# Two accumulators, one on VectorE and one on GpSimd, for the softmax sums of the forgetting heads

## The chip, the core and the metric

The kernel runs on one core of a Trainium2 chip. The metric is the device time of one execution in microseconds (us); a kernel's time is the median of its runs. Five engines with instruction queues of their own matter here: TensorE (PE, its weight loads shown apart as PEld), VectorE (DVE), ScalarE (ACT), GpSimd (POOL) and SyncE (SP, which issues DMAs). They run side by side and wait for each other on semaphores; each works through its queue strictly in order.

## The reference, cut to what matters

One layer of a streaming encoder: a projection, two kinds of attention over a prompt of 2048 tokens, a small cached attention for eight decode streams, a gated merge and an output projection. The change touches only the forgetting attention of the prompt:

```python
s = jnp.einsum('bqhd,bkhd->bhqk', q, kf) * SCALE
s = s + jnp.swapaxes(c, 1, 2)[..., :, None] - ck[:, :, None, :]   # cumulative log-forget
s = jnp.where(kpos[None, :] <= qp[:, None], s, NEG_INF)           # causal
p = jax.nn.softmax(s, axis=-1)
return jnp.einsum('bhqk,bkhd->bqhd', p, vf)
```

For each query the softmax needs the sum of the exponentials over all keys up to the query itself. There are 8 forgetting heads of width 64. The other kind, differential attention, takes the difference of two softmaxes and is not touched.

## The kernel before

The program has three stages: the projections with the decode attention mixed in (until about 1330 us), the prompt attention (`prompt_attention`, about 1330 to 2200 us) and the merge.

The prompt attention works on eight pairs of maps, `f` = 0 to 7. Even `f` are pairs of forgetting heads, odd `f` differential heads. The queries of a pair are cut into four blocks of 512 (`Q` = 0 to 3, block number `b` = 4 f + Q). For a block there are two passes:

- Pass A (`A_UNITS`) finds the constant that is subtracted before the exponential. PE writes scores into `sa` (two buffers), DVE takes the row maximum (`a_nmax`, line 1955; for differential heads it first adds a bias, line 1952), and for differential heads ACT takes exponentials and their sum (line 1891). PE may write into a buffer of `sa` again when DVE (forgetting) or ACT (differential) is through with it. Pass A runs ahead of pass B by about nine units, so while a forgetting pair is in pass B, pass A is at the later blocks of that pair and then at the differential pair behind it.
- Pass B (`B_UNITS`) goes over key tiles of 128 keys: `kt` = 0 to 4 Q + 3. For each tile, a unit `u`, PE makes the transposed scores `sb` (lines 2086, 2087), ACT writes the exponentials into a slot of `e` (line 1924; six slots, each 128 keys x 2 maps x 512 queries), and PE multiplies them with the values (`product`, line 2111). The last four tiles of a block lie on the causal edge: POOL zeroes the upper triangle of one 128 x 128 square per map (line 1843, called the mask below), and fewer queries are valid, so the tile is 1024, 768, 512 and 256 columns wide.

The sums of the exponentials over the 128 keys of a tile are not taken tile by tile. DVE adds the tiles of a block elementwise into `run` (event `"R"`): the first add takes tiles 0 and 1 straight from `e` (line 2024), and each later tile is added to `run` (line 2027). At the end of the block PE multiplies a matrix of ones with `run` (event `"SUM"`, line 2136), which gives the sums over keys. `run` has two buffers, used by turns. ACT then takes logarithm, copy and reciprocal of the sums (lines 1874 to 1877), copies the block's product out of PSUM (line 1883), and POOL divides with one Newton step (event `"O"`, lines 1826 to 1832).

The order of all this is written out once, in `events()`, and each engine goes over the same list and does its own part. In the step of unit `u` the list holds: scores and exponential of `u`; `("R", u - 2)`; one or two pass A units; for odd `u` the products of units `u - 3` and `u - 2`. Where `u - 2` is the last unit of a block, `("SUM", b)` stands between the two products. So on DVE the last add of a block stands behind the maxima of the step before, and on PE `SUM` stands behind the scores of the two first units of the next block:

```python
            elif ev[0] == "SUM":
                b = ev[1]
                ...
                pe.wait_ge(e_added, n_added[b_last[b] + 1])
```

ACT may overwrite a slot of `e` when the unit six before has been multiplied and added. Between these events stand the steps `("F", b, n)`, which turn the maxima of pass A into a row of constants: small DVE operations (lines 1961 to 1992), a transpose on PE (line 2143), and four DMAs issued by POOL (line 1851), which POOL issues after waiting for DVE's line 1992.

Of the kernel before, what the change touches and what calls it, by code (L numbers as in the profile page):

```python
# [25 lines left out]
P = 128  # L26
# [1455 lines left out]
def prompt_attention(nc, d, keep, link):  # L1482
# [12 lines left out]
    with ExitStack() as space:  # L1495
        s.ctx = space
        with ExitStack() as small:
            s.ctx = small
            with ExitStack() as early:
                lam_prod = Scope(nc, early, "a_", keep).sb("lam_prod", [P, 2, HD])  # L1500
            nmax, total = s.sb("nmax", [P, 2, 2, 8]), s.sb("total", [P, 2, 2, 8])
            nm, gap, log_sum, const = (s.sb(n, [P, 2, 8]) for n in ("nm", "gap", "log_sum", "const"))
            scaled_sum = s.sb("scaled_sum", [P, 2, 8])
            c_hi, c_lo = s.sb("c_hi", [8, P], F32R), s.sb("c_lo", [8, P], F32R)
            ident, ident16 = s.sb("ident", [P, P]), s.sb("ident16", [P, P], BF16)
            lam_in, lam = s.sb("lam_in", [P, 4, HD]), s.sb("lam", [P, 8])
            causal = s.sb("causal", [P, 1, P], BF16)
            v = [s.sb("v0", [P, PROMPT_TILES, P])]
            link["v0"] = v[0]
            run = s.sb("run", [P, 2, MAPS, QUERIES])  # L1510
            ones = s.sb("ones", [P, HD])
            o_raw, o_inv = s.sb("o_raw", [P, QUERIES]), s.sb("o_inv", [P, QUERIES])
# [24 lines left out]
    a_biased, b_biased = s.sem("a_biased"), s.sem("b_biased")  # L1537
    e_masked, e_added, ones_made = s.sem("e_masked"), s.sem("e_added"), s.sem("ones_made")
# [21 lines left out]
    n_added = list(itertools.accumulate([0] + [not is_diff(b) and kt > 0 for b, kt in B_UNITS]))  # L1560
# [237 lines left out]
    def gpsimd(pool, events):  # L1798
        for ev in events:
# [19 lines left out]
            elif ev[0] == "O" and not is_diff(ev[1]):  # L1819
# [13 lines left out]
                pool.wait_ge(o_divided, n_total[b + 1])  # L1833
            elif ev[0] == "E" and on_edge(*B_UNITS[ev[1]]):
# [20 lines left out]
    def scalar(act, events):  # L1855
        for ev in events:
# [52 lines left out]
            elif ev[0] == "E":  # L1909
                u = ev[1]  # L1910
                cols = valid(u)
                for m in range(MAPS):
                    if in_band(*B_UNITS[u]):
                        act.wait_ge(b_biased, 2 * n_band[u] + m + 1)
                    else:
                        act.wait_ge(b_scored, 2 * u + m + 1)
                    if m == 0 and u >= E_SLOTS:

                        if is_diff(B_UNITS[u - E_SLOTS][0]):
                            act.wait_ge(w_made, n_diff[u - E_SLOTS + 1])  # L1920
                        else:
                            act.wait_ge(multiplied, u - E_SLOTS + 1)
                            act.wait_ge(e_added, n_added[u - E_SLOTS + (2 if B_UNITS[u - E_SLOTS][1] == 0 else 1)])
                    nc.scalar.activation(e[:, u % E_SLOTS, m, cols], sb_[m][:, cols], ACT.Exp).then_inc(e_made, 1)  # L1924

    def vector(dve, events):
        for ev in events:
# [82 lines left out]
            elif ev[0] == "R" and not is_diff(B_UNITS[ev[1]][0]) and B_UNITS[ev[1]][1] > 0:  # L2010
                u = ev[1]
                b, kt = B_UNITS[u]
                cols, n = valid(u), n_total[b] % 2
                now, sum_ = e[:, u % E_SLOTS, :, cols], run[:, n, :, cols]
# [3 lines left out]
                if kt == 1:  # L2018
                    if n_total[b] >= 2:
                        dve.wait_ge(totalled, n_total[b] - 1)  # L2020
                    before = e[:, (u - 1) % E_SLOTS]
                    if cols.start:
                        nc.vector.tensor_copy(run[:, n, :, 0:cols.start], before[:, :, 0:cols.start])
                    nc.vector.tensor_tensor(sum_, before[:, :, cols], now, ALU.add).then_inc(e_added, 1)
                else:
                    dve.wait_ge(e_added, n_added[u])
# [9 lines left out]
    def tensor(pe, events):  # L2036
# [78 lines left out]
        for ev in events:  # L2115
# [13 lines left out]
            elif ev[0] == "SUM":  # L2129
                b = ev[1]  # L2130
                n = n_total[b] % 2
# [3 lines left out]
                for m in range(MAPS):  # L2135
                    last = nc.tensor.matmul(cT[m * HD:(m + 1) * HD, :], ones[:], run[:, n, m, :], start=True, stop=True)
# [144 lines left out]
```

## Time and profile before

| | |
|---|---|
| median of 3 runs | 2607.64 us (2605.27 to 2612.8) |
| the profiled execution, its own time | 2605.0 us |
| its span in the profile | 2603.2 us |
| PE busy | 2478.4 us, 95% |
| DVE busy | 1374.3 us, 53% |
| ACT busy | 942.9 us, 36% |
| POOL busy | 386.0 us, 15% |

Times in the trace count from the start of the span. The share of busy time is an average over three stages that are limited by different things; the prompt attention is about a third of the span, and the forgetting pairs are half of that, four stretches of about 110 us. A matmul's end is modelled, so a busy PE is not a PE at its peak. In a timeline, the number in brackets is how long the engine had stood idle ahead of the instruction, and what ended it.

### The profile page before, as it was taken

To read this page: it belongs to the slowest core of one execution; us is meant where nothing else is said; L and a number is where in the kernel's file an instruction comes from. 1 tells how busy PE (TensorE), PEld (TensorE's weight loads), DVE (VectorE), ACT (ScalarE), POOL (GpSimd) and SP (SyncE) were. 2 spreads that over 40 slices of the span, in tenths; PEclk is the share of its full clock that TensorE was granted. 3 is DMA by queue.
4 is the path that set the end of the run, shared out by engine and by line. 5 is a ranking of instruction groups with operands and counts; after the bars stand their busy time and mean duration, and the time that the engine had idled before them with its cause. 6 is when DMAs were issued, how large, how long until landed. Compare 5 with 4: busy or idle time off the path is not lost.

```text
span 2603.2 us, 35097 instructions
## 1 busy us (share of the span) xinstructions
PE 2478.4 (95%) x13569; PEld 1977.2 (76%) x13569; DVE 1374.3 (53%) x2227; ACT 942.9 (36%) x1869; POOL 386.0 (15%) x398
## 2 busy tenths in 40 slices
PE   7999999999999999999988899899899989999998
PEld 5788888789999999999855565565565556888897
DVE  5311123315443333542368888788788786655553
ACT  4123331112222222111136645654664666322221
POOL 0100001121100000112352113103212242000000
PEclk9999999999999999999989999999999999999999
DMA  5688888958987666888560523235054023544432
GB/s 153 161 223 207 202 210 206 209 138 243 244 237 226 207 215 181 233 206 175 145 158 9 126 50 89 55 77 130 5 131 107 28 83 108 181 133 130 143 118 89
DMA packets 583892, 388.65 MB, mean 149 GB/s; under 512 B 318672, under 2 KB 538776, under 8 KB 577416
## 3 DMA queue, kind: packets, MB, share of 16 engines
q1 hardware_dynamic: 574592, 367.80, 53.8%
q0 software_dynamic: 9136, 18.63, 2.1%
q8 instruction: 107, 1.75, 0.3%
q14 instruction: 57, 0.47, 0.1%
HBM read 284.83 MB, written 134.79 MB: 161 GB/s over the span
## 4 chain that ended last, share of the span: by engine, by line
PE 75%; DVE 6%; SPq 5%; ACT 5%; issue 4%; DMA 3%; POOL 1%; DVEq 0%; ACTq 0%; POOLq 0%
PE p_acc L876 13%; PE p_acc L881 12%; PE p_acc L880 12%; PE a_op L2111 5%; PE a_sb L2086 4%; PE a_sb L2087 3%; PE a_op L2108 3%; PE a_sa L2064 2%; PE a_sa L2067 2%; PE e_U L1428 2%; PE e_U L1430 2%; PE e_U L1429 2%; ACT a_e L1924 2%; DVE a_nmax L1955 2%; PE a_sa L2065 2%
## 5 line engine op out<-in xcount | busy, mean ns | idle before, releaser
L876 PE MATMUL p_acc<-p_h_hi,p_w_hi 128*128 128x384 f32 (+1 forms) x1960 | 716.1, 365 | 11.9 <-DVE p_ev L586 5.5
L881 PE MATMUL p_acc<-p_h_hi,p_w_lo 128*128 128x384 f32 (+1 forms) x1920 | 688.0, 358 | 0.0
L880 PE MATMUL p_acc<-p_h_lo,p_w_hi 128*128 128x384 f32 (+1 forms) x1920 | 687.8, 358 | 0.0
L1955 DVE TENSOR_REDUCE a_nmax<-a_sa 128x1 f32<-128x1024 f32 (+7 forms) x384 | 347.2, 911 | 125.0 <-PE a_sa L2069 45.1
L1924 ACT ACTIVATE a_e<-a_sb 128x512 f32<-128x512 f32 (+3 forms) x640 | 310.4, 533 | 278.5 <-PE a_sb L2087 183.8
L876 PEld LDWEIGHTS p_acc<-p_h_hi,p_w_hi 128*128 128x128 f32 x1960 | 370.8, 189 | 52.7 <-issue 12.8
L881 PEld LDWEIGHTS p_acc<-p_h_hi,p_w_lo 128*128 128x128 f32 x1920 | 362.1, 189 | 30.4
L880 PEld LDWEIGHTS p_acc<-p_h_lo,p_w_hi 128*128 128x128 f32 x1920 | 362.6, 189 | 29.0
L692 DVE TENSOR_TENSOR p_w_lo<-p_raw,p_w_hi 128x1024 fp32r<-128x1024 f32 x96 | 125.6, 1308 | 368.8 <-ACT p_w_hi L619 368.7
L2086 PE MATMUL a_sb<-a_q,a_k 128*128 128x512 f32 (+2 forms) x640 | 276.5, 436 | 20.6 <-ACT a_e L1924 18.1
L2087 PE MATMUL a_sb<-a_q,a_k 68*128 68x512 f32 (+2 forms) x640 | 237.1, 374 | 0.0
L619 ACT CAST p_w_hi<-p_raw 128x1024 fp32r<-128x1024 f32 x98 | 102.4, 1045 | 337.8 <-DMA p_raw<-in_w_in 253.4
L599 POOL TENSOR_SCALAR p_ev_hi<-p_ev 128x896 fp32r<-128x896 f32 (+1 forms) x32 | 35.6, 1113 | 1164.3 <-DVE p_ev L586 910.5
L2086 PEld LDWEIGHTS a_sb<-a_q,a_k 128*128 128x128 f32 x640 | 124.0, 194 | 107.6 <-ACT a_e L1924 52.4
L1891 ACT ACTIVATE a_sa<-a_sa,a_nmax 128x1024 f32<-128x1024 f32 (+4 forms) x192 | 162.3, 846 | 51.8 <-DVE a_nmax L1955 50.7
L2064 PE MATMUL a_sa<-a_k,a_q 128*128 128x512 f32 (+4 forms) x320 | 131.5, 413 | 41.3 <-ACT a_sa L1891 41.2
L2111 PE MATMUL a_op<-a_e,a_v 128*64 128x512 f32 (+3 forms) x640 | 145.9, 570 | 3.6 <-issue 3.6
L2108 PE MATMUL a_op<-a_w,a_v 128*128 128x512 f32 (+3 forms) x320 | 147.1, 541 | 1.3 <-ACT a_o_raw L1883 0.8
L2087 PEld LDWEIGHTS a_sb<-a_q,a_k 68*128 68x128 f32 x640 | 124.2, 194 | 23.1 <-issue 10.1
L574 ACT ACTIVATE p_ev<-p_acc 128x384 f32<-128x384 f32 (+1 forms) x80 | 42.8, 534 | 271.9 <-PE p_acc L881 271.8
L2064 PEld LDWEIGHTS a_sa<-a_k,a_q 128*128 128x128 f32 x320 | 61.7, 193 | 100.4 <-ACT a_sa L1891 76.9
L2027 DVE TENSOR_TENSOR a_run<-a_run,a_e 128x1024 f32<-128x1024 f32 (+3 forms) x128 | 137.2, 1072 | 0.6
(233 smaller groups left out, 3475.6 us busy)
## 6 DMA issues: line engine op xcount, KB each, us to landing
p_raw<-in_w_in SPq DMA_DIRECT2D x98, 512.0 KB, 5.7
s_k_raw<-scratch_kS SPq DMA_DIRECT2D x64, 512.0 KB, 6.9
scratch_kS<-in_cache_fox_k SPq DMA_DIRECT2D x32, 512.0 KB, 6.6
scratch_kS<-in_cache_diff_k SPq DMA_DIRECT2D x32, 512.0 KB, 6.4
s_v_raw<-in_cache_fox_v SPq DMA_DIRECT2D x8, 2048.0 KB, 11.0
s_v_raw<-in_cache_diff_v SPq DMA_DIRECT2D x8, 2048.0 KB, 10.0
a_q<-scratch_q_hi SPq DMA_DIRECT2D x32, 512.0 KB, 13.3
a_k<-scratch_k_hi SPq DMA_DIRECT2D x32, 512.0 KB, 15.2
```

Source lines behind the costliest of these rows:

```text
L876: nc.tensor.matmul(acc[a % 2][:, 0:n], hi, h_hi[p][:, k, at:at + n], start=(k == 0), stop=False)
L880: nc.tensor.matmul(acc[a % 2][:, 0:n], hi, h_lo[p][:, k, at:at + n], start=False, stop=False)
L881: last = nc.tensor.matmul(acc[a % 2][:, 0:n], lo, h_hi[p][:, k, at:at + n], start=False, stop=(k == DK - 1))
L1891: nc.scalar.activation(scores_of(ev[1]), scores_of(ev[1]), ACT.Exp, bias=nmax[:, b % 2, c, col:col + 1], accum_out=total[:, b % 2, c, col: ...
L1924: nc.scalar.activation(e[:, u % E_SLOTS, m, cols], sb_[m][:, cols], ACT.Exp).then_inc(e_made, 1)
L1955: nc.vector.tensor_reduce(nmax[:, b % 2, c, col:col + 1], scores_of(ev[1]), axes, ALU.max, negate=True).then_inc(a_maxed, 1)
L2027: nc.vector.tensor_tensor(sum_, sum_, now, ALU.add).then_inc(e_added, 1)
L2064: nc.tensor.matmul(out, q1[z][m][:, qs], k1[z][m][:, k0:k0 + wide], start=True, stop=False)
L2086: nc.tensor.matmul(out, k1[z][m][:, ks], q1[z][m][:, qs], start=True, stop=False)
L2087: nc.tensor.matmul(out, k2[z][m][0:ROW_C + 2, ks], q2[z][m][0:ROW_C + 2, qs], start=False, stop=True).then_inc(b_scored, 1)
L2108: last = nc.tensor.matmul(op[:, cols], v[z][:, kt, :], w[:, u % W_SLOTS, cols], start=(kt == 0), stop=final)
L2111: last = nc.tensor.matmul(op[m * HD:(m + 1) * HD, cols], v[z][:, kt, m * HD:(m + 1) * HD], e[:, u % E_SLOTS, m, cols], start=(kt == 0), st ...
```

## The change

In the blocks with `Q` > 0 of the forgetting pairs, the tiles are summed in two accumulators, `run` (DVE) and `run_p` (POOL), each with a single buffer. DVE adds tiles 0 and 1 as before, then the even tiles from 4 on. POOL adds the odd tiles 3 to 4 Q + 1, its first add taking tiles 2 and 3 straight from `e`. When DVE comes to the last tile (4 Q + 3), it first adds `run_p` to `run` over the whole width (the join), waits for that on its own semaphore, and then adds the last tile. Blocks with `Q` = 0 stay on DVE. ACT's wait for a slot of `e` is for whichever engine adds the tile that lay in it. DVE's first add of a block now waits for `SUM` of the block before, since `run` has one buffer.

```diff
-            run = s.sb("run", [P, 2, MAPS, QUERIES])
+            run, run_p = (s.sb(n, [P, MAPS, QUERIES]) for n in ("run", "run_p"))
...
-    n_added = list(itertools.accumulate([0] + [not is_diff(b) and kt > 0 for b, kt in B_UNITS]))
+    by_pool = lambda b, kt: not is_diff(b) and b % BLOCKS > 0 and kt % 2 == 1 and 3 <= kt <= 4 * (b % BLOCKS) + 1
+    held = lambda b, kt: kt == 0 or kt == 2 and b % BLOCKS > 0
+    joins = lambda b, kt: b % BLOCKS > 0 and kt == 4 * (b % BLOCKS) + 3
+
+    def dve_adds(b, kt):
+
+        if is_diff(b) or held(b, kt) or by_pool(b, kt):
+            return 0
+        return 2 if joins(b, kt) else 1
+
+    n_added = list(itertools.accumulate([0] + [dve_adds(b, kt) for b, kt in B_UNITS]))
+    n_pooled = list(itertools.accumulate([0] + [by_pool(b, kt) for b, kt in B_UNITS]))
...
+            elif ev[0] == "R" and by_pool(*B_UNITS[ev[1]]):
+                u = ev[1]
+                b, kt = B_UNITS[u]
+                cols = valid(u)
+                now, sum_ = e[:, u % E_SLOTS, :, cols], run_p[:, :, cols]
+                pool.wait_ge(e_made, 2 * u + 2)
+                if on_edge(b, kt):
+                    pool.wait_ge(e_masked, n_edge[u + 1])
+                if kt == 3:
+                    if n_added[b_first[b]]:
+                        pool.wait_ge(e_added, n_added[b_first[b]])
+                    nc.gpsimd.tensor_tensor(sum_, e[:, (u - 1) % E_SLOTS, :, cols], now, ALU.add).then_inc(p_added, 1)
+                else:
+                    pool.wait_ge(p_added, n_pooled[u])
+                    nc.gpsimd.tensor_tensor(sum_, sum_, now, ALU.add).then_inc(p_added, 1)
...
-                            act.wait_ge(e_added, n_added[u - E_SLOTS + (2 if B_UNITS[u - E_SLOTS][1] == 0 else 1)])
+                            reader = u - E_SLOTS + (1 if held(*B_UNITS[u - E_SLOTS]) else 0)
+                            if by_pool(*B_UNITS[reader]):
+                                act.wait_ge(p_added, n_pooled[reader + 1])
+                            else:
+                                act.wait_ge(e_added, n_added[reader + 1])
...
                 if kt == 1:
-                    if n_total[b] >= 2:
-                        dve.wait_ge(totalled, n_total[b] - 1)
+                    if n_total[b]:
+                        dve.wait_ge(totalled, n_total[b])
...
                 else:
-                    dve.wait_ge(e_added, n_added[u])
+                    before = n_added[u]
+                    dve.wait_ge(e_added, before)
+                    if joins(b, kt):
+                        dve.wait_ge(p_added, n_pooled[u])
+                        nc.vector.tensor_tensor(run[:], run[:], run_p[:], ALU.add).then_inc(e_added, 1)
+                        dve.wait_ge(e_added, before + 1)
                     nc.vector.tensor_tensor(sum_, sum_, now, ALU.add).then_inc(e_added, 1)
...
-                    last = nc.tensor.matmul(cT[m * HD:(m + 1) * HD, :], ones[:], run[:, n, m, :], start=True, stop=True)
+                    last = nc.tensor.matmul(cT[m * HD:(m + 1) * HD, :], ones[:], run[:, m, :], start=True, stop=True)
```

## Rows read from the trace of the kernel before

**Rows 1.** The page: busy us by engine, and the chain that ended last.

```profile
PE 2478.4 (95%) x13569; PEld 1977.2 (76%) x13569; DVE 1374.3 (53%) x2227; ACT 942.9 (36%) x1869; POOL 386.0 (15%) x398
...
PE 75%; DVE 6%; SPq 5%; ACT 5%; issue 4%; DMA 3%; POOL 1%; DVEq 0%; ACTq 0%; POOLq 0%
```

**Rows 2.** Busy time by stretch, one forgetting pair: us, PE, PEld, DVE, ACT, POOL.

```profile
1549.60:1660.00 110.40, 100.69 (x445) 55.96 (x444) 89.52 (x120) 65.87 (x149) 35.41 (x41) 0.98 0.35 79
```

**Rows 3.** Waits in that stretch: us in total, times, longest.

```profile
PE a_sa L2064 <- ACT a_sa L1891: 7.0, 9, 1.6
...
ACT a_sa L1891 <- DVE a_nmax L1955: 10.7, 11, 2.4
```

**Rows 4.** The chain, 1320 to 2260 us, longest pieces: start, us, what.

```profile
1371.87 1.22 DVE a_run L2027
...
1805.98 1.22 DVE a_run L2027
```

**Rows 5.** Groups on DVE, 1330 to 2204 us, by shape: count, busy us, mean ns.

```profile
L2027 DVE TENSOR_TENSOR a_run<-a_run,a_e 128x1024 f32<-128x1024 f32 x84 | 108.3, 1289 | 0.6
...
L2027 DVE TENSOR_TENSOR a_run<-a_run,a_e 128x768 f32<-128x768 f32 x12 | 11.4, 949 | 0.0
```

**Rows 6.** Timeline at the end of block 9 (Q = 1): start, us, engine, line.

```profile
1573.36 1.22 DVE L1955 TENSOR_REDUCE a_nmax<-a_sa 128x1 f32<-128x1024 f32 x1
...
1574.49 0.42 DVE L2027 TENSOR_TENSOR a_run<-a_run,a_e 128x256 f32<-128x256 f32 x1
...
1575.02 0.23 PEld L2136 LDWEIGHTS a_cT<-a_run,a_ones 128*64 128x64 f32 x4 [0.31 <-issue]
```

**Rows 7.** Timeline at the end of block 10 (Q = 2).

```profile
1610.40 0.43 DVE L1952 TENSOR_TENSOR a_sa<-a_sa,a_band 128x256 f32<-128x256 f32 x1
...
1611.87 0.41 DVE L2027 TENSOR_TENSOR a_run<-a_run,a_e 128x256 f32<-128x256 f32 x1
...
1612.40 0.23 PEld L2136 LDWEIGHTS a_cT<-a_run,a_ones 128*64 128x64 f32 x4 [0.23 <-issue]
```

**Rows 8.** Timeline at the end of block 11 (Q = 3).

```profile
1662.66 1.23 DVE L1955 TENSOR_REDUCE a_nmax<-a_sa 128x1 f32<-128x1024 f32 x1 [1.45 <-PE a_sa L2065]
...
1665.48 0.42 DVE L2027 TENSOR_TENSOR a_run<-a_run,a_e 128x256 f32<-128x256 f32 x1
...
1666.01 0.33 PEld L2136 LDWEIGHTS a_cT<-a_run,a_ones 128*64 128x64 f32 x4 [2.05 <-issue]
...
1666.04 1.98 PE L2136 MATMUL a_cT<-a_run,a_ones 128*64 128x512 f32 x4 [1.26 <-DVE a_gap L1969]
```

**Rows 9.** One line, L2027: ns shortest/median/longest.

```profile
L2027 DVE TENSOR_TENSOR a_run<-a_run,a_e x128: 415/1215/2121, 1336.7 to 2103.8; 128x1024 f32<-128x1024 f32 x84, 128x512 f32<-128x512 f32 x16, 128x256 f32<-128x256 f32 x16, 128x768 f32<-128x768 f32 x12
```

**Rows 10.** Timeline of DVE and of POOL, 1581 to 1586 us.

```profile
1581.22 3.45 DVE L2027 TENSOR_TENSOR a_run<-a_run,a_e 128x1024 f32<-128x1024 f32 x2
...
1581.26 2.33 POOL L1830 TENSOR_TENSOR a_o_inv<-a_o_inv,a_o 128x512 f32<-128x512 f32 x1
1583.66 2.14 POOL L1832 TENSOR_TENSOR a_o<-a_o_raw,a_o_inv 128x512 f32<-128x512 f32 x1
```

**Rows 11.** Groups on POOL by shape: busy us, mean ns.

```profile
L601 POOL TENSOR_TENSOR p_ev_lo<-p_ev,p_ev_hi 128x1152 fp32r<-128x1152 f32 x16 | 44.4, 2777 | 1.3
...
L1826 POOL TENSOR_TENSOR a_o<-a_o,a_o_inv 128x512 f32<-128x512 f32 x16 | 20.4, 1276 | 120.2 <-ACT a_o_raw L1883 120.2
```

**Rows 12.** Timelines of POOL, DVE, ACT and PEld, block 10, 1601 to 1608 us.

```profile
1601.65 0.41 POOL L1843 TENSOR_SCALAR_AFFINE_SELECT a_e<-a_e 128x256 f32<-128x256 f32 x1 [3.51 <-ACT a_e L1924]
...
1603.24 1.25 DVE L2027 TENSOR_TENSOR a_run<-a_run,a_e 128x1024 f32<-128x1024 f32 x1
...
1605.80 0.77 ACT L1891 ACTIVATE a_sa<-a_sa,a_nmax 128x640 f32<-128x640 f32 x1 [1.55 <-DVE a_nmax L1955]
...
1607.45 0.19 PEld L2064 LDWEIGHTS a_sa<-a_k,a_q 128*128 128x128 f32 x1 [0.60 <-issue]
```

**Rows 13.** Busy time and granted clock (third from the end), 1662 to 1668 us.

```profile
1662.00:1668.00 6.00, 4.74 (x18) 2.25 (x17) 3.45 (x10) 1.32 (x5) 0.00 (x0) 0.56 0.01 3
```

More of the change, by code:

```diff
@@ L1537, in prompt_attention @@
     a_biased, b_biased = s.sem("a_biased"), s.sem("b_biased")
+    p_added = s.sem("p_added")
     e_masked, e_added, ones_made = s.sem("e_masked"), s.sem("e_added"), s.sem("ones_made")
@@ L2009, in vector @@
                                                e[:, u % E_SLOTS, 0, cols], ALU.mult, ALU.add).then_inc(w_made, 1)
-            elif ev[0] == "R" and not is_diff(B_UNITS[ev[1]][0]) and B_UNITS[ev[1]][1] > 0:
+            elif ev[0] == "R" and dve_adds(*B_UNITS[ev[1]]):
                 u = ev[1]
                 b, kt = B_UNITS[u]
-                cols, n = valid(u), n_total[b] % 2
-                now, sum_ = e[:, u % E_SLOTS, :, cols], run[:, n, :, cols]
+                cols = valid(u)
+                now, sum_ = e[:, u % E_SLOTS, :, cols], run[:, :, cols]
                 dve.wait_ge(e_made, 2 * u + 2)
@@ L2018, in vector @@
                 if kt == 1:
-                    if n_total[b] >= 2:
-                        dve.wait_ge(totalled, n_total[b] - 1)
+                    if n_total[b]:
+                        dve.wait_ge(totalled, n_total[b])
                     before = e[:, (u - 1) % E_SLOTS]
                     if cols.start:
-                        nc.vector.tensor_copy(run[:, n, :, 0:cols.start], before[:, :, 0:cols.start])
+                        nc.vector.tensor_copy(run[:, :, 0:cols.start], before[:, :, 0:cols.start])
                     nc.vector.tensor_tensor(sum_, before[:, :, cols], now, ALU.add).then_inc(e_added, 1)
                 else:
-                    dve.wait_ge(e_added, n_added[u])
+                    before = n_added[u]
[4 more added lines that the diff above has]
+                        dve.wait_ge(e_added, before + 1)
                     nc.vector.tensor_tensor(sum_, sum_, now, ALU.add).then_inc(e_added, 1)
@@ L2130, in tensor @@
                 b = ev[1]
-                n = n_total[b] % 2
                 pe.wait_ge(ones_made, 1)
```

## The prediction

> **What bounds the kernel now.** The page comes first. PE is busy for 95% of the span, DVE for 53%, POOL for 15%; the chain that ended last runs over PE for 75% and over DVE for 6% [rows 1]. So half of the work that is to move to POOL lies on an engine that has time left on the average. Averages over three stages say little, so the next view is the busy time of one forgetting pair alone, 1549.6 to 1660 us: of 110.4 us PE is busy 100.7, DVE 89.5, ACT 65.9 and POOL 35.4 [rows 2]. In this stretch DVE is loaded too, which is the case for the change. The other three pairs read the same within 2 us.
>
> Does PE wait for DVE there? In the waits of the stretch PE's largest is for ACT's exponential of pass A, line 1891, 7.0 us in 9 waits, and ACT waits 10.7 us for DVE's maxima [rows 3]. I followed each of those waits back in the timeline. Ahead of the maximum in question DVE mostly stood idle until PE had made the scores, or ACT was busy with the exponential of pass B that stands before it in the list. An add of DVE is in the chain's longest pieces once per pair, 1.22 us, four in all, the first at 1371.87 and the third at 1805.98 us [rows 4]. Each of them adds tile 4 of the block with Q = 2, an even tile, which stays on DVE.
>
> Then the end of a block, where the adds do have somebody waiting. In block 9 DVE's last add ends at 1574.91 and PE loads the ones for SUM at 1575.02 [rows 6]; in block 10 it is 1612.28 and 1612.40 [rows 7], in block 11 1665.90 and 1666.01 [rows 8]. All sixteen forgetting blocks have this 0.11 to 0.12 us: SUM is released by DVE's last add and by nothing else. In blocks of Q = 3 PE even stands idle for 1.26 us ahead of it (the weight loads 2.05 us) [rows 8]; the trace names a small operation behind the add as releaser there, as that one ended last.
>
> **The change part by part.**
>
> *What leaves DVE.* Per pair the full-width adds of tiles 2, 3 (Q = 1), 2, 3, 5, 7 (Q = 2) and 2, 3, 5, 7, 9, 11 (Q = 3), twelve, and three of 768 columns; three full-width joins come. With the median 1.22 us of a full add [rows 9] and 0.95 us of the narrower one [rows 5] that is 12 x 1.22 + 3 x 0.95 - 3 x 1.22 = 13.8 us less per pair, 55 us in all. I cost this at 0 us of gain. It is bounded by nothing below, as the chain shows, and above by PE's waits for line 1891, 7.0 us per pair [rows 3]. I take the lower end because the only add in the chain's long pieces stays [rows 4].
>
> *What POOL gets.* An add of 512 columns takes POOL 1.28 us, one of 1152 columns 2.78 us on the average [rows 11]; for 1024 columns I take 2.5 us, for 768 1.9 us. Per pair nine of the one and three of the other make 28 us on top of the 35.4 of 110.4 us [rows 2]. POOL has room. Its late adds are covered by the six slots of `e`: an exponential waits for the add of the unit six before, some 16 us earlier at 110.4 us for 40 units. The masks that queue behind an add in POOL come up to 2.5 us later; the products and adds that need them come 4 us and more after. POOL's add of tiles 4 Q + 1 is ready before the join, as it can start two steps earlier. Each costs nothing behind those covers; without them, up to 2.5 us each.
>
> *The join.* It stands where nothing covers it, between the last maximum and the last add, the one that releases SUM. It can't run earlier: ahead of it DVE waits for the last tile's exponential and mask. It takes one full add, 1.22 us, and the add behind it waits for its semaphore: of two such dependent adds in a row, 3.45 us together [rows 10], one took 2.12 [rows 9] and the other 1.22, which leaves 0.11 us between. So SUM comes 1.33 us later, less what DVE gains by arriving earlier. Does it arrive earlier? For Q = 3 no: the maximum before the last add began after 1.45 us of idling for PE [rows 8]. For Q = 2 no: the pass A work at 1610.40 stands behind the add of tile 10, which stays [rows 7]. For Q = 1 by about 0.2 us: the maximum at 1573.36 [rows 6] was late by that against PE's scores. PE's queue holds little to run meanwhile: its weight loads idle 0.31 and 0.23 us before SUM already [rows 6, 7]. I take 0.06 us of cover for Q = 2. Behind SUM, in order, wait the block's last product on PE, the logarithm and all later exponentials on ACT, and through these the next scores; nothing there overtakes, so the delay is passed on whole. Per pair: 1.1 (Q = 1) + 1.27 (Q = 2) + 1.33 (Q = 3) = 3.7 us, over four pairs 14.8 us. The bounds: 0 if PE had other work, 4 x 3 x 1.33 = 16 us.
>
> *DVE and POOL at once.* DVE's first add at 1581.22 kept its 1.22 us; POOL's operation that began at 1581.26 took 2.33 us in place of 1.28 [rows 10, 11]; DVE's second add, begun while POOL was at it, took 2.12 us [rows 9, 10], and POOL's next, 2.14 us. Each time the later one stands still until the earlier one is through. After the change a DVE add that starts inside a POOL add waits for its rest, up to 2.5 us. One place leads to PE: in block 10 POOL's mask ends at 1602.06 and its add of tile 7 would follow until 1604.6, across the DVE add at 1603.24; the next maximum is 1.3 us later, and with it the exponential of 1605.80, which then ends at 1607.9 instead of 1606.57. PE needs that at 1607.45 [rows 12], so some 0.5 us are left over. I add 0.4 us per pair for a like meeting in Q = 1, an estimate between nothing and the 0.68 us or so that an add lasts there. Four pairs: 3.6 us, bounds 0 and 4 x 3 x 1.3 = 15 us.
>
> *The clock.* Around PE's stall before SUM in block 11 the granted clock is 0.56 of full speed, that is partly at 1.2 in place of 2.4 GHz, and the four matmuls of SUM take 1.98 us [rows 8, 13]. Whether a new stall of 1.3 us brings such a drop no row decides. Eight of them (Q = 1 and 2) may: between 0 and 8 times about 1 us, half of those 1.98 us; I take two of them, 2 us.
>
> *The rest* costs nothing: `run` with one buffer, since DVE's first add of a block stands behind maxima of scores that PE makes after the SUM before; a few semaphore waits.
>
> The sum is 14.8 + 3.6 + 2 = 20.4 us on the profiled execution's 2605.0 us, 2625 us. That execution lies 2.6 us under the median of 2607.64 us, so against the median it is +18 us; I stay at 2625.
>
> **The rivals.**
>
> *DVE's relief reaches PE* (faster). If half of PE's 7.0 us of waits per pair [rows 3] went with the 13.8 us of DVE work and SUM came no later, it would be 4 x 3.5 = 14 us less, 2591 us. It decides from the point where more than 3.7 us of PE's waits go per pair. For it speaks DVE's 81% load in the stretch [rows 2]; against it that those waits begin with DVE idle.
>
> *The join is hidden* (no change). If DVE's lateness before the last add were as large as the join in Q = 1 and 2, only the joins of Q = 3 would be seen: 4 x 1.33 = 5 us, 2610 us. Against it: lateness there is 0.2 us at most.
>
> *DVE and POOL block each other on PE's way* (slower still). At the upper bounds of the last two parts, 15 + 15 + 8 = 38 us, 2643 us. The Trainium skill, page "SBUF — State Buffer", section "Who interferes with whom", states this as a rule: a VectorE instruction with two SBUF inputs and a GpSimd instruction that reads SBUF exclude each other for the whole instruction, and who is issued first decides. By that rule, the trace agrees: 2.12 us in place of 1.22. For this rival speaks that POOL's adds will be under way in a quarter of the stretch; against it that DVE idles 21 us in it [rows 2] and can wait there at no cost.
>
> **How the numbers follow.** The forecast (join seen in every block, 2612 to 2640 us on its own) gets 0.66, the hidden join 0.14, the relief 0.08, the blocking 0.12. A measurement of this kernel tells about 0.3% from no change, 7.8 us. The hidden join counts as same, with a little of the forecast's lower end: 0.15; faster 0.08, slower 0.77. The range for 8 in 10 reaches from 2608, which takes in most of the hidden join, to 2645 us, which takes in the blocking; the relief and the ends of the others stay outside.
>
> **What would show it.** In the changed profile: DVE's busy time some 45 to 55 us lower, POOL's over 110 us higher; at each of the twelve block ends a full-width add on `run` and `run_p`, SUM about 0.11 us after the add behind it, PE's idle time before SUM over 1 us; POOL adds longer than 2.5 us where a DVE add was first, and DVE adds over 1.22 us where POOL's was. Each forgetting stretch should be 4 to 6 us longer, the differential ones unchanged. The prediction is wrong if SUM starts when the products before it end, or if PE's waits for line 1891 shrink by more than 3.7 us per pair.

## The result, and the profile after

The kernel got slower: 2628.7 us median of 6 runs (2626.0 to 2629.83), against 2606.68 us (2603.14 to 2612.97) for the kernel before in 6 runs. The ratio is 1.0078, 95% interval 1.0063 to 1.0094; that is 20 us by the ratio and 22 us between the medians. The profiled execution took 2629.83 us, its span 2627.3 us; it is the longest of the six, and the one before, 2605.0 us, was among the shorter ones of its kernel, so the two profiles lie 24.8 us apart. In the changed kernel the lines of the prompt attention have moved: DVE's later adds are L2063, the join L2061, POOL's adds L1857 (first of a block) and L1860, `SUM` L2171, the mask L1870, the exponential of pass B L1955.

The page after, the lines that answer to [rows 1]:

```profile
PE 2486.2 (95%) x13569; PEld 1979.7 (75%) x13569; DVE 1350.1 (51%) x2179; ACT 942.5 (36%) x1869; POOL 481.9 (18%) x446
...
PE 75%; DVE 7%; ACT 5%; SPq 4%; issue 4%; DMA 3%; POOL 1%; DVEq 0%; ACTq 0%; POOLq 0%
```

POOL is busy 96 us longer, DVE only 24 us shorter. The groups by shape tell why (mean ns of one behind the comma); they answer to [rows 5, 11]:

```profile
L2063 DVE TENSOR_TENSOR a_run<-a_run,a_e 128x1024 f32<-128x1024 f32 x36 | 75.3, 2091 | 0.0
...
L1860 POOL TENSOR_TENSOR a_run_p<-a_run_p,a_e 128x1024 f32<-128x1024 f32 x24 | 60.1, 2503 | 5.9 <-ACT a_e L1955 5.3
...
L1857 POOL TENSOR_TENSOR a_run_p<-a_e 128x1024 f32<-128x1024 f32 x12 | 28.5, 2373 | 0.6
...
L1860 POOL TENSOR_TENSOR a_run_p<-a_run_p,a_e 128x768 f32<-128x768 f32 x12 | 21.9, 1826 | 0.0
...
L2061 DVE TENSOR_TENSOR a_run<-a_run,a_run_p 128x1024 f32<-128x1024 f32 x12 | 14.6, 1216 | 0.0
```

POOL's adds have the durations that were taken, 2.5 and 1.8 us. But the 36 full adds that stay on DVE now take 2091 ns on the average in place of 1289, while the join, which starts when POOL's last add is done, takes 1216. What left DVE came back for the most part as time in which it stands blocked: 36 x (2.09 - 1.22) = 31 us.

Did PE feel that? The end of block 9 (Q = 1), which answers to [rows 6]:

```profile
1584.39 1.23 DVE L1986 TENSOR_REDUCE a_nmax<-a_sa 128x1 f32<-128x1024 f32 x1 [0.32 <-PE a_sa L2105]
1585.53 1.22 DVE L2061 TENSOR_TENSOR a_run<-a_run,a_run_p 128x1024 f32<-128x1024 f32 x1
1586.79 0.43 DVE L2063 TENSOR_TENSOR a_run<-a_run,a_e 128x256 f32<-128x256 f32 x1
...
1587.33 0.23 PEld L2171 LDWEIGHTS a_cT<-a_run,a_ones 128*64 128x64 f32 x4 [1.38 <-issue]
1587.36 1.08 PE L2171 MATMUL a_cT<-a_run,a_ones 128*64 128x512 f32 x4 [0.96 <-DVE a_run L2063]
```

The order is maximum, join, last add, `SUM`; the join and the 0.04 us gap behind it stand where nothing stood before, and PE idles 0.96 us for DVE's last add where it had not idled. The maximum now begins right behind PE's scores (idle 0.32), so DVE does come earlier, by the 0.2 us that the prediction allowed. The end of block 11 (Q = 3), which answers to [rows 8]:

```profile
1678.27 1.23 DVE L1986 TENSOR_REDUCE a_nmax<-a_sa 128x1 f32<-128x1024 f32 x1 [1.46 <-PE a_sa L2101]
...
1681.09 1.22 DVE L2061 TENSOR_TENSOR a_run<-a_run,a_run_p 128x1024 f32<-128x1024 f32 x1
1682.35 0.42 DVE L2063 TENSOR_TENSOR a_run<-a_run,a_e 128x256 f32<-128x256 f32 x1
...
1682.92 1.80 PE L2171 MATMUL a_cT<-a_run,a_ones 128*64 128x512 f32 x4 [3.41 <-DVE a_gap L2000]
```

PE idles 3.41 us in place of 1.26. Only 1.3 us of that is a later `SUM` (measured from the next block's first exponential); the rest is PE arriving sooner, since in this trace the clock stood at full until then (the products ahead of `SUM` took 0.65 us in place of 1.12), and the clock fell behind `SUM` instead of ahead of it.

The waits of the whole attention stage (us in total, times, longest), first the kernel before, then after:

```profile
PE a_sa L2064 <- ACT a_sa L1891: 41.2, 49, 1.9
...
PE a_cT L2136 <- DVE a_gap L1969: 5.0, 4, 1.6
```

```profile
PE a_sa L2100 <- ACT a_sa L1918: 41.8, 52, 1.9
...
PE a_cT L2171 <- DVE a_gap L2000: 12.2, 4, 3.4
PE a_cT L2171 <- DVE a_run L2063: 8.2, 8, 1.1
```

PE's wait for `SUM` went from 5.0 to 20.4 us, in all twelve blocks with a join and nowhere else; its largest wait, the one that DVE's relief might have shortened, stayed.

Over the stretch from the first exponential of block 1 to that of block 31, the stage and its granted clock (third number from the end) read, in the kernel before and after:

```profile
1336.40:2164.40 828.00, 759.73 (x3217) 459.05 (x3216) 676.60 (x1066) 491.13 (x1074) 209.00 (x261) 0.98 0.33 77
```

```profile
1339.30:2190.10 850.80, 767.03 (x3216) 461.98 (x3215) 650.78 (x1018) 491.21 (x1074) 305.79 (x308) 0.97 0.32 75
```

The stretch is 22.8 us longer. Added up from all the records of the trace: PE idles 15.4 us more ahead of `SUM` and the same elsewhere (63.4 us against 63.3), and it runs 54.6 us at the lower of the clock's two levels in place of 41.0. What that costs can be read from block 11, which has the same waits (5.38 and 5.36 us) in this kernel and in the first experiment below:

```profile
1620.11:1674.79 54.68, 49.30 (x199) 27.61 (x197) 38.60 (x47) 34.79 (x76) 27.32 (x23) 0.94 0.02 6
```

```profile
1617.72:1669.14 51.42, 46.06 (x199) 26.31 (x197) 41.34 (x54) 34.69 (x75) 12.29 (x16) 1.00 0.02 6
```

At 0.94 of full speed 0.12 of 54.68 us, some 6.6 us, were spent at half speed, and the block is 3.3 us longer: half a microsecond for each. So 13.6 us more at the lower level are about 6.5 us, an estimate, and with the 15.4 us that is 22 of the 22.8 us.

### The profile page after: what moved, and what is told of

Its sections match the earlier page's. It is cut to its first block, busy times and chain, and to the rows that moved or that the text cites. A ratio compares the mean times of both kernels' runs of the same rounds, so it can differ in the third digit from the quotient of the medians.

```text
span 2627.3 us, 35094 instructions
## 1 busy us (share of the span) xinstructions
PE 2486.2 (95%) x13569; PEld 1979.7 (75%) x13569; DVE 1350.1 (51%) x2179; ACT 942.5 (36%) x1869; POOL 481.9 (18%) x446
## 4 chain that ended last, share of the span: by engine, by line
PE 75%; DVE 7%; ACT 5%; SPq 4%; issue 4%; DMA 3%; POOL 1%; DVEq 0%; ACTq 0%; POOLq 0%
PE p_acc L876 13%; PE p_acc L880 13%; PE p_acc L881 13%; PE a_op L2147 5%; PE a_sb L2122 4%; PE a_sb L2123 3%; PE a_op L2144 3%; PE a_sa L2100 2%; PE a_sa L2103 2%; PE e_U L1428 2%; ACT a_e L1955 2%; PE e_U L1430 2%; PE e_U L1429 2%; DVE a_nmax L1986 2%; PE a_sa L2101 2%
## 5 line engine op out<-in xcount | busy, mean ns | idle before, releaser
L1986 DVE TENSOR_REDUCE a_nmax<-a_sa 128x1 f32<-128x1024 f32 (+7 forms) x384 | 346.8, 910 | 131.8 <-PE a_sa L2105 47.8
L1955 ACT ACTIVATE a_e<-a_sb 128x512 f32<-128x512 f32 (+3 forms) x640 | 310.3, 533 | 281.4 <-PE a_sb L2123 185.7
L2122 PE MATMUL a_sb<-a_q,a_k 128*128 128x512 f32 (+2 forms) x640 | 276.5, 436 | 20.7 <-ACT a_e L1955 18.1
L1428 PE MATMUL e_U<-e_y_hi,e_up_hi 128*128 128x384 f32 (+1 forms) x384 | 128.5, 335 | 4.7 <-DVE e_t L1364 2.4
```

Source lines behind the costliest of these rows:

```text
L1428: nc.tensor.matmul(out, hi, y_hi[:, ft, 0:width(c)], start=(k == 0), stop=False)
L1986: nc.vector.tensor_reduce(nmax[:, b % 2, c, col:col + 1], scores_of(ev[1]), axes, ALU.max, negate=True).then_inc(a_maxed, 1)
L2122: nc.tensor.matmul(out, k1[z][m][:, ks], q1[z][m][:, qs], start=True, stop=False)
```

## The experiments

For each kernel the same sums over the stretch from block 1 to block 31 stand in this table; "lower clock" is the time at the lower level.

| kernel | ratio to before (95%) | stretch | PE idle ahead of SUM | PE idle elsewhere | lower clock |
|---|---|---|---|---|---|
| before | | 828.0 | 5.0 | 63.3 | 41.0 |
| the change | 1.0078 (1.0063 to 1.0094) | 850.8 | 20.4 | 63.4 | 54.6 |
| the change, again | 1.0073 (1.0057 to 1.0088) | 846.3 | 19.0 | 63.7 | 49.1 |
| join alone | 1.0062 (1.0043 to 1.0080) | 843.7 | 18.5 | 63.2 | 52.8 |
| half a join | 1.0042 (1.0028 to 1.0057) | 841.7 | 13.9 | 61.9 | 56.7 |
| two joins | 1.0164 (1.0145 to 1.0184) | 876.7 | 35.8 | 60.6 | 95.9 |
| no join | 1.0004 (0.9993 to 1.0014) | 827.5 | 5.5 | 63.9 | 37.5 |
| relief alone | 1.0002 (0.9992 to 1.0012) | 830.6 | 5.3 | 63.4 | 47.8 |
| the change, tail early | 1.0041 (1.0025 to 1.0057) | 836.5 | 0.0 | 74.2 | 41.0 |
| join early | 1.0028 (1.0018 to 1.0038) | 840.7 | 5.7 | 63.8 | 69.3 |
| join on PE | 1.0012 (1.0002 to 1.0023) | 837.1 | 0.0 | 65.6 | 38.4 |
| before, tail early | 0.9967 (0.9954 to 0.9980) | 819.6 | 0.0 | 65.6 | 28.9 |

**The join alone.** All adds stay on DVE as before; only the join is made, of an accumulator that was zeroed once.

```diff
-    by_pool = lambda b, kt: not is_diff(b) and b % BLOCKS > 0 and kt % 2 == 1 and 3 <= kt <= 4 * (b % BLOCKS) + 1
-    held = lambda b, kt: kt == 0 or kt == 2 and b % BLOCKS > 0
+    by_pool = lambda b, kt: False
+    held = lambda b, kt: kt == 0
...
+                if b == 0:
+                    nc.gpsimd.memset(run_p[:], 0.0).then_inc(p_added, 1)
...
-                        dve.wait_ge(p_added, n_pooled[u])
+                        dve.wait_ge(p_added, 1)
```

> All adds stay on VectorE as in the kernel before; only a full-width add of an accumulator that holds zeros stands ahead of the last tile's add in the twelve blocks with Q > 0, where the changed kernel has its join. Theory A (the loss is the join on the way to SUM): twelve joins of 1.33 us, less what cover there is, 15 us, and a little for a lower clock: 2619 to 2626 us against about 2607 of before; PE waits ahead of SUM 1.0 us for Q = 1, 1.2 us for Q = 2 and 1.3 us more than before for Q = 3. Rival B (the loss is VectorE and GpSimd blocking each other): nothing blocks here, so within 5 us of before, 2604 to 2612 us.

It took 2622.79 us against 2609.31, ratio 1.0062. PE's waits for `SUM` in it:

```profile
PE a_cT L2173 <- DVE a_gap L2002: 9.5, 4, 2.5
PE a_cT L2173 <- DVE a_run L2065: 9.0, 8, 1.5
```

18.5 us, nearly what the whole change has. The join by itself makes most of the loss.

**No join.** The changed kernel without the join, so tile 2 and the odd tiles from 3 to 4 Q + 1 are left out of the sums; all else, POOL's adds too, is as in the change.

```diff
-        return 2 if joins(b, kt) else 1
+        return 1
...
-                    if joins(b, kt):
-                        dve.wait_ge(p_added, n_pooled[u])
-                        nc.vector.tensor_tensor(run[:], run[:], run_p[:], ALU.add).then_inc(e_added, 1)
-                        dve.wait_ge(e_added, before + 1)
```

> The changed kernel without the join: GpSimd adds its tiles into its accumulator, which nobody reads, so the sums leave out the odd tiles. Theory A: the join's 15 us are gone and the blocking of VectorE and GpSimd (about 4 us) and a part of the clock stay: 2608 to 2615 us; PE's wait ahead of SUM is as in the kernel before. Rival B: the time stays near that of the changed kernel, 2622 to 2630 us.

2608.6 us, ratio 1.0004: the loss is gone, and PE's waits for `SUM` are 5.5 us as before. DVE's full adds are blocked here just as in the change (mean 2110 ns), and that costs next to nothing. Next to nothing, but a little, in the blocks with Q = 2, as the next run shows.

**The relief alone.** As above, and the adds that had moved to POOL are made by nobody.

```diff
-            elif ev[0] == "R" and by_pool(*B_UNITS[ev[1]]):
...
-                    nc.gpsimd.tensor_tensor(sum_, sum_, now, ALU.add).then_inc(p_added, 1)
```

> The adds that the change takes from VectorE are made by nobody, and there is no join: the sums leave out tile 2 and the odd tiles from 3 to 4 Q + 1. This is the relief of VectorE alone. Theory A: no add that goes has PE waiting for it, so the time stays within 3 us of before, 2603 to 2610 us. Rival C (the relief is worth something and hides a larger cost of join and blocking): 2601 us or less, down to 2591 us.

2609.0 us, ratio 1.0002. DVE has 73 us less to do than before, and nothing of it reaches the end: the first rival is out. The two kernels without a join differ only in POOL's adds, so a block with Q = 2 at full clock in each (first no join, block 10; then relief alone, block 26) shows what those cost:

```profile
1573.99:1609.53 35.54, 31.13 (x143) 17.33 (x142) 23.13 (x40) 20.75 (x52) 18.31 (x17) 1.00 0.43 96
```

```profile
2015.51:2050.60 35.09, 30.94 (x143) 17.28 (x142) 21.24 (x39) 20.76 (x52) 10.45 (x14) 1.00 0.40 95
```

0.45 us. The place is the one that the prediction named in block 10 [rows 12]; in the changed kernel it reads:

```profile
1612.36 0.41 POOL L1870 TENSOR_SCALAR_AFFINE_SELECT a_e<-a_e 128x256 f32<-128x256 f32 x1 [3.51 <-ACT a_e L1955]
1612.74 2.35 POOL L1860 TENSOR_TENSOR a_run_p<-a_run_p,a_e 128x1024 f32<-128x1024 f32 x1
1613.96 2.22 DVE L2063 TENSOR_TENSOR a_run<-a_run,a_e 128x1024 f32<-128x1024 f32 x1
...
1616.51 0.08 PEld L2178 LDWEIGHTS a_cT<-a_ident,a_const 128*8 128x8 f32 x1 [0.25 <-DVE a_const L2015]
...
1618.63 0.44 PE L2100 MATMUL a_sa<-a_k,a_q 128*128 128x384 f32 x1 [0.19 <-ACT a_sa L1918]
```

POOL's add follows its mask, DVE's add begins inside it and takes 2.22 us, and PE waits twice, 0.25 us for a transpose and 0.19 us for the exponential. In the same sums PE's idle time outside `SUM` is 4.4 us per block of Q = 2 where POOL adds and 4.15 where it doesn't; for Q = 1 (0.84) and Q = 3 (4.3) it is the same.

**Half a join.** The join alone, over the first map's 512 columns.

```diff
-                        nc.vector.tensor_tensor(run[:], run[:], run_p[:], ALU.add).then_inc(e_added, 1)
+                        nc.vector.tensor_tensor(run[:, 0, :], run[:, 0, :], run_p[:, 0, :], ALU.add).then_inc(e_added, 1)
```

> A dose of the join: as in the run with the join alone (all adds on DVE, run_p zeroed once and added into run ahead of the last add in the blocks with Q > 0), but the join takes only the 512 columns of the first map, about 0.65 us in place of 1.22 us. Theory A (SUM stands on DVE's path with nothing beside it, so every microsecond of added work ahead of the last add is passed on, and the clock adds its part): PE idles ahead of SUM some 0.5 (Q = 1), 0.5 (Q = 2) and 0.7 us more (Q = 3) in the blocks with a join, 7 us more in all than before, time 1.002 to 1.005 of before. Theory B (what costs is not the length of the join but the second semaphore wait in DVE's queue ahead of the last add): as with the full join, 1.005 to 1.008. Theory C (a threshold: PE rides over delays under about 1 us): 0.999 to 1.001.

**Two joins.** The join alone, made twice in a row.

```diff
                         nc.vector.tensor_tensor(run[:], run[:], run_p[:], ALU.add).then_inc(e_added, 1)
                         dve.wait_ge(e_added, before + 1)
+                        nc.vector.tensor_tensor(run[:], run[:], run_p[:], ALU.add).then_inc(e_added, 1)
+                        dve.wait_ge(e_added, before + 2)
```

> A double dose: as in the run with the join alone, but the full-width join of the zeroed run_p is made twice in a row ahead of the last add, 2.66 us in place of 1.33 us. Theory A (passed on whole, one for one): PE idles ahead of SUM about 2.4 (Q = 1, 2) and 3.7 to 4.8 us (Q = 3), some 29 to 30 us more in all than before, and with the clock's part the time is 1.011 to 1.015 of before. Theory B (PE's loss saturates, as ACT and DVE catch up behind the stall): under twice the single join's gain in time, 1.007 to 1.010. Theory C (each longer stall costs the clock more than the stall itself): over 1.016.

Half a join (680 ns) gave 2621.1 us against 2608.38, ratio 1.0042; two joins gave 2654.41 us, 1.0164. PE's waits for `SUM`, half a join first:

```profile
PE a_cT L2173 <- DVE a_gap L2002: 9.2, 4, 2.5
...
PE a_cT L2173 <- DVE a_run L2065: 4.7, 8, 0.9
```

```profile
PE a_cT L2175 <- DVE a_run L2067: 19.1, 8, 2.7
...
PE a_cT L2175 <- DVE a_gap L2002: 16.7, 4, 4.7
```

By dose: 5.0, 13.9, 18.5 and 35.8 us ahead of `SUM` for none, a half, one and two joins. By PE's idle time half a join is no step to the full price, so it isn't the second wait in DVE's queue that costs, and it isn't ridden over either. (The time alone would not decide this: its interval, 1.0028 to 1.0057, reaches into theory B's range.) With the gap of 0.04 us behind each join, the twelve blocks got 8.6, 15.1 and 30.2 us more of DVE's work ahead of `SUM`; PE's idle time there rose by 8.9, 13.5 and 30.8 us. The rise from none to two is what theory A told (29 to 30): between a half and two the delay is passed on nearly one for one, with no threshold and no saturation to be seen. The time of two joins lies just above A's 1.011 to 1.015, with an interval that reaches to both sides of the bound to theory C. The trace says of what it is made: the stretch is 48.7 us longer than before, PE's idle time in all 28.1 us; the other 20.6 us come with 54.9 us more at the lower clock. The stall is the larger part, and the clock adds most of its length again.

Six microseconds from `SUM` on at the end of block 9, in the changed kernel (idle 0.96 us ahead of it) and with two joins (2.40 us):

```profile
1587.30:1593.30 6.00, 5.16 (x25) 2.81 (x27) 3.98 (x4) 4.15 (x8) 2.58 (x2) 1.00 1.04 206
```

```profile
1594.60:1600.60 6.00, 5.89 (x21) 3.54 (x23) 2.92 (x3) 3.66 (x8) 2.44 (x3) 0.64 1.06 215
```

In the changed kernel none of the eight stalls of 0.95 to 1.13 us at the ends of Q = 1 and 2 is followed by a drop; with two joins, seven of the eight stalls there (19.1 us together, the longest 2.7) end in one.

**The change with its tail early.** If the place of the join is what costs, it can be moved: the last add of a block, and the join with it, go one step earlier in the list, ahead of that step's maxima.

```diff
-            if u >= 2:
+            if u >= 2 and u - 2 != b_last[B_UNITS[u - 2][0]]:
                 out.append(("R", u - 2))
+            if u >= 1 and u - 1 == b_last[B_UNITS[u - 1][0]]:
+                out.append(("R", u - 1))
```

> The changed kernel with the event of a block's last add, and with it the join, one step earlier in the list: directly behind the add of the tile before, ahead of the maxima of that step. Nothing is left out. Theory A: SUM is released before PE comes to it for Q = 1 and 3 and late by at most 0.5 us for Q = 2, while the maxima of that step come up to 1.7 us later; 12 to 18 us of the loss come back: 2608 to 2617 us. Rival B: only the order changes, the blocking stays, 2622 us or more.

2617.37 us, ratio 1.0041: about half of the loss went, some 10 us by the ratios, where theory A told 12 to 18; the time lies just above its range. PE doesn't wait for `SUM` at all any more, but the join now stands ahead of maxima, and other waits grew:

```profile
PE a_sb L2124 <- ACT a_e L1957: 21.7, 29, 1.3
...
PE a_op L2146 <- ACT a_o_raw L1912: 7.4, 4, 2.2
```

Before, these were 18.1 and 0.8 us. DVE has 1.2 us more to do in that step wherever it stands.

**The join early in the block.** For Q = 2 and 3 POOL adds only the tiles up to 4 Q - 3, and the join is made at tile 4 Q - 1, four tiles before the end; Q = 1 stays on DVE.

```diff
-    by_pool = lambda b, kt: not is_diff(b) and b % BLOCKS > 0 and kt % 2 == 1 and 3 <= kt <= 4 * (b % BLOCKS) + 1
-    held = lambda b, kt: kt == 0 or kt == 2 and b % BLOCKS > 0
-    joins = lambda b, kt: b % BLOCKS > 0 and kt == 4 * (b % BLOCKS) + 3
+    by_pool = lambda b, kt: not is_diff(b) and b % BLOCKS > 1 and kt % 2 == 1 and 3 <= kt <= 4 * (b % BLOCKS) - 3
+    held = lambda b, kt: kt == 0 or kt == 2 and b % BLOCKS > 1
+    joins = lambda b, kt: b % BLOCKS > 1 and kt == 4 * (b % BLOCKS) - 1
```

> GpSimd takes tiles 2, 3 and the odd ones up to 4 Q - 3 (Q = 2 and 3 only), and VectorE joins at tile 4 Q - 1, four adds ahead of the end, where the block's tail follows as in the kernel before; nothing is left out. Eight joins in place of twelve, all away from SUM. Theory A (a join costs only where SUM waits for it, adds that leave VectorE are worth nothing): PE's idle time ahead of SUM is back at 5 us in all, and the time within 0.2% of before: ratio 0.998 to 1.002. Rival D (any join costs its own 1.3 us wherever it stands, as VectorE is short of time): 8 x 1.3 = 10 us, ratio 1.004.

2616.66 us against 2609.14, ratio 1.0028, a miss for the theory that only the place of the join counts. PE's idle time is that of before within 1.2 us, yet its stretch is 12.7 us longer, with 69.3 us at the lower clock:

```profile
1335.60:2176.30 840.70, 771.22 (x3216) 466.47 (x3216) 654.75 (x1041) 490.97 (x1074) 267.19 (x283) 0.96 0.33 76
```

28 us more at the lower level, at half a microsecond each, would account for the whole of it, and PE's busy time is 11.5 us longer than before. Rival D is not borne out either: PE doesn't wait for the joins, and eight of 1.3 us are not in its idle time. Why the clock fell more often in a kernel whose stalls add up to the same I could not settle.

**The join on PE.** DVE makes no join, as in the run without one; PE multiplies the ones with `run_p` as well and accumulates, which is 24 more matmuls in the code (48 in the trace). POOL's first add of a block now waits for the `SUM` before, which reads `run_p`.

```diff
-                    if n_added[b_first[b]]:
-                        pool.wait_ge(e_added, n_added[b_first[b]])
+                    if n_total[b]:
+                        pool.wait_ge(totalled, n_total[b])
...
+                split = b % BLOCKS > 0
+                if split:
+                    pe.wait_ge(p_added, n_pooled[b_last[b] + 1])
+                    for m in range(MAPS):
+                        nc.tensor.matmul(cT[m * HD:(m + 1) * HD, :], ones[:], run_p[:, m, :], start=True, stop=False)
...
-                    last = nc.tensor.matmul(cT[m * HD:(m + 1) * HD, :], ones[:], run[:, m, :], start=True, stop=True)
+                    last = nc.tensor.matmul(cT[m * HD:(m + 1) * HD, :], ones[:], run[:, m, :], start=not split, stop=True)
```

> The changed kernel without VectorE's join: for Q > 0, SUM multiplies the ones with both accumulators into the same PSUM bank, GpSimd's first, ahead of the wait for VectorE's last add. Nothing is left out. PE has 24 matmuls more, about 1.05 us for each of twelve blocks, 12.6 us; in Q = 3 they fall into the 1.26 us in which PE waited anyway. Theory A: 8 x 0.8 to 8 x 1.05 plus 4 x 0 to 4 x 0.3, 6 to 10 us, and no lower clock, as PE does not idle longer than before: ratio 1.002 to 1.004. Rival D: VectorE's join was not what cost, so the time stays above ratio 1.006.

2613.32 us, ratio 1.0012 (1.0002 to 1.0023): less than the 1.002 to 1.004 of theory A. The idle time ahead of `SUM` is gone, since PE is at the matmuls of `run_p` while DVE makes its last add; for that PE has some 12 us more of work (busy 771.45 us against 759.73). It is the cheapest way to join here, and still no gain: the relief it serves is worth nothing.

**The kernel before with its tail early.** The dose runs say that each microsecond between DVE's last add and `SUM` counts, and the kernel before has 5.0 us of such waiting itself, in four waits, one of them in [rows 8]. So the same edit of the list was made in the kernel before, with nothing of the change.

```diff
-            if u >= 2:
+            if u >= 2 and u - 2 != b_last[B_UNITS[u - 2][0]]:
                 out.append(("R", u - 2))
+            if u >= 1 and u - 1 == b_last[B_UNITS[u - 1][0]]:
+                out.append(("R", u - 1))
```

> The kernel before with the event of a block's last add one step earlier in the list; nothing is left out. Theory A: SUM no longer waits for VectorE, which is 5 us of PE's idle time; a part of it comes back as a wait for ACT, which copies the product out of PSUM only after the sums: 1 to 5 us faster, ratio 0.998 to 1.000. Rival: the wait moves whole, ratio 1.000 to 1.001.

2600.83 us against 2609.14, ratio 0.9967 (0.9954 to 0.9980): faster than both kernels, and by more than expected. PE's end of block 11 in it:

```profile
1661.79 1.24 DVE L2029 TENSOR_TENSOR a_run<-a_run,a_e 128x512 f32<-128x512 f32 x2
...
1664.99 1.23 DVE L1957 TENSOR_REDUCE a_nmax<-a_sa 128x1 f32<-128x1024 f32 x1 [0.89 <-PE a_sa L2067]
...
1665.77 1.12 PE L2113 MATMUL a_op<-a_e,a_v 128*64 128x256 f32 x4
...
1666.68 1.92 PE L2138 MATMUL a_cT<-a_run,a_ones 128*64 128x512 f32 x4
```

DVE's last two adds are through 2 us before the maximum that the last of them used to stand behind, and `SUM` follows the products with no idle time. Of the 5.0 us, 2.3 came back as PE's wait for ACT's copy of the product (line 1885, 0.8 to 3.1 us); the clock gave some 6 us on top by the estimate above (28.9 us at the lower level in place of 41.0); how much of that part would return in other traces is not shown. A narrow add costs nothing ahead of the maxima; the full-width join did.

**The change once more.** The changed kernel, unedited, run beside the three kernels above.

> The changed kernel itself once more, beside the others on one chip, for a second trace and a narrower interval. Theory A: PE's idle time ahead of SUM is again about 20 us in all, 15 us more than before, and its other idle time unchanged; what is left of the loss, 6 to 8 us, goes with the time at the lower clock, which is 10 to 15 us longer in the attention than before: ratio 1.007 to 1.010. Rival B (blocking of VectorE and GpSimd): PE's other idle time is several us longer.

2629.93 us, ratio 1.0073. PE idles 14.0 us more ahead of `SUM` than in the kernel before, its other idle time is unchanged (63.7 us), and it spends 8.1 us more at the lower clock, short of the 10 to 15 that were told. The first part repeats from trace to trace (15.4 and 14.0 us), the second less so (13.6 and 8.1 us).

## Why the prediction was right, and where it was not

**What leaves DVE, at 0 us: shown.** The relief alone moves nothing (1.0002), and PE's wait for the exponential of pass A stays between 39.9 and 42.6 us in every kernel, two joins and relief alike. The forecast of DVE's busy time, 45 to 55 us lower, was wrong: it fell by 24 us, since the adds that stay are blocked. The prediction knew of blocking, but counted the removed adds at their free duration and the remaining ones as unchanged.

**POOL's adds, covered: shown.** 2.50 and 1.83 us were measured for 2.5 and 1.9 taken. No exponential and no product waits for POOL; with POOL's adds and no join the ratio to before is 1.0004 (0.9993 to 1.0014). POOL's busy time rose by 96 us, not by more than 110: 12 x 2.37 + 24 x 2.50 + 12 x 1.83 = 110 us were added, and 14 us went elsewhere. The relief alone shows where: with fewer adds on DVE and none moved to POOL, POOL's own operations are already 20 us shorter (188.4 us against 209.0 in the stretch).

**The join, 14.8 us: shown, and the largest term.** Predicted 1.1, 1.27 and 1.33 us for Q = 1, 2 and 3. Against the first exponential of the next block, `SUM` comes 1.08 us later for Q = 1 and 1.23 to 1.31 us for Q = 2. For Q = 3 it is 1.26 us in two blocks and 0.71 and 0.78 us in the two others. The gap between the join and the last add was taken as 0.11 us and is 0.04, so a join adds 1.26 us and not 1.33. PE's idle time ahead of `SUM` rose by 15.4 us, near the 14.8 in part by luck: Q = 1 and 2 gave 8.2 us of the 9.5 told, Q = 3 gave 7.2 us where 5.3 were told, and there only 4.0 us are a later `SUM`; for the rest PE came sooner, as in block 11 above. What carries the term is that the idle time follows the length of the join from a half to two. The rival that the join is hidden is out: nothing hid it but the 0.2 us in Q = 1.

**DVE and POOL at once, 3.6 us: the step that failed, by half or more.** The named meeting in block 10 happened as told, 2.22 us in place of 1.25 and 0.45 us left for PE against 0.5 predicted. The like meeting in Q = 1, put at 0.4 us by an estimate, costs nothing: PE's idle time there is 0.84 us with POOL's adds and without. So 4 x 0.45 = 1.8 us, and the changed kernel itself has room for less: 0.9 us of its 22.8 are left when `SUM` and the clock are taken off. The rival at 2643 us fails at the same point: DVE is blocked for 31 us, twice the 15 us at which that rival put PE's loss, but in places where it would have idled. The Trainium skill, page "SBUF — State Buffer", section "Who interferes with whom", has such a pair exclude each other for the whole instruction. By that rule, the trace agrees: 2091 ns on the average, and 1216 for the join, which meets no POOL add. What a blocked add costs, the runs say, depends on who waits for DVE there.

**The clock, 2 us: too small, and in the wrong place.** The term was put on the eight new stalls of Q = 1 and 2, and its price was read from the drop around the `SUM` of block 11 [rows 13]. None of the eight brought a drop. And the drop in block 11 was not brought by the stall ahead of that `SUM`. In the kernel before, PE had waited 1.87 us for pass A until 1661.41; its products at 1663.66 already ran at the lower clock (granted 0.50 from 1662.7 to 1664.7 us), and only behind them came the 1.26 us of idling. The rows are those of the kernel before, then of the changed kernel, where the same products ran at full speed:

```profile
1661.41 0.50 PE L2064 MATMUL a_sa<-a_k,a_q 128*128 128x512 f32 x1 [1.87 <-ACT a_sa L1891]
...
1663.66 1.12 PE L2111 MATMUL a_op<-a_e,a_v 128*64 128x256 f32 x4
```

```profile
1678.86 0.65 PE L2147 MATMUL a_op<-a_e,a_v 128*64 128x256 f32 x4
```

Around the `SUM` of Q = 3 the four places together spend 27.3 us at the lower clock in the kernel before and 27.3 us in the changed one. The lower clock took 13.6 us more in the profiled execution and 8 us more in the second one, about 4 to 6.5 us of time. In the profiled execution all of it lies inside the blocks of Q = 2 and 3 (27.3 us against 13.7): all four blocks of Q = 3 lose clock behind PE's old wait of 1.55 us for pass A. With the join alone none of them does, at the same waits; there the extra lies around the `SUM` of Q = 3 (41 us against 27.3). Which of those waits is followed by a drop differs from trace to trace, and no run decides what tips it.

**The rest, at nothing: shown.** The single buffer of `run` and the added waits are also in the kernel without a join, which is as fast as the kernel before.

The sum was 20.4 us; measured are 20 us by the ratio and 22 us between the medians. It came out because the large term was right, and by some luck: of the two small ones, blocking was at least 1.8 us too high and the clock 2 to 4.5 us too low. The stretches were told less well than the sum. From the block with Q = 1 to the end of the one with Q = 3, the four forgetting pairs are 6.1, 4.4, 4.1 and 2.8 us longer where 4 to 6 were told, as the clock fell in other places than before. The first three differential stretches, told as unchanged, are 1.1 to 2.2 us longer; the increase lies in the first block of each, which holds the `SUM` of the block with Q = 3 before it.

## What to carry to other kernels

Splitting a reduction over two engines moves work off an engine, but its join lands where the consumer is released; price the join there first, one for one, and count the relief only as far as a wait of the bounding engine begins while the relieved engine is busy. If the end of a chain of adds releases the bounding engine, look at what stands ahead of it in its engine's queue: here moving the last narrow add ahead of its step's maxima gave 8 us, where taking the adds of half the tiles off that engine gave nothing. And an idle time of the bounding engine can cost more than its length, as two joins did (30.8 us of stall, 43 us of time by its ratio).

## What the runs showed of the hardware that was not expected

A DVE add took 3.87 us, more than the POOL add that it met and a free DVE add together (2.39 and 1.22). The changed kernel's DVE and POOL in block 3:

```profile
1421.86 0.52 POOL L1878 DMA_DIRECT2D a_q<-a_c_lo  x1
1422.01 3.87 DVE L2063 TENSOR_TENSOR a_run<-a_run,a_e 128x1024 f32<-128x1024 f32 x1
1422.39 5.73 POOL L1860 TENSOR_TENSOR a_run_p<-a_run_p,a_e 128x1024 f32<-128x1024 f32 x2
```

It begins while POOL issues a DMA, 0.38 us ahead of POOL's first add, and yet ends only after that add is through; whether the issue itself held it up, no run tells. So the start in a row does not always say which of the two went first. The same length returns once in every block of Q = 3. Blocked time counts as busy in the profile: 1350.1 us for DVE after, though 55 us of adds had left.

The granted clock made a part of every difference: from 28.9 us at the lower level in the fastest kernel to 95.9 in the slowest. Stalls of PE of about 1 us at the ends of Q = 1 and 2 were not followed by a drop (0 of 8), stalls of 2.4 us on the average were in 7 of 8 places, and behind the old waits of 1.55 us it went either way.
